# A two-layer recurrent trunk on 8 cores: units drawn from five streams by priority, waits by chunk, rope tables turned by an angle

## What was changed

1. **Planner.** Five lists in place of three: fronts (projections), dense, backs (recurrences of layer 0 and HGRN2), chains (gates and rope; S5 and glu), tables. `spread` goes. `follows` gets the dependences that the order within one list held before. `weave` first works out for each unit the longest chain of costs behind it (`chain`), and then, among the units that could begin within 0.05 us of the first one, takes the one with the longest chain, 90 less for dense units. Tables and consts no longer count from DVE's free time but like the rest.
2. **Waits per chunk.** DVE marks each of the 8 `hn` chunks; `proj` takes a list of waits, one ahead of each matmul, for the first tile that reads a norm's result and for the first tile of each `ff2` (16 waits). Nothing else in `proj` changes.
3. **Rope.** Cosine and sine are computed for block 0 alone, stored in DRAM (`ropeT`), loaded again for each later block, and turned by the block's angle: four DVE passes. ACT has no part in it after block 0.
4. **Weights ahead.** Code to cast weights early into DRAM (`cast_ahead`), driven by the list `AHEAD`, which is empty: it issues nothing.

```diff
-def spread(few, many, start=0.0, end=1.0):
...
     if kind == "rope":
-        return 0, 1.5, 6.0
+        return (0, 1.5, 6.0) if b == 0 else (0, 0, 1.2)
...
+def lag(step, u, need):
+    if step[0] == "load":
+        return 12.0
+    if need[0][0] == "norm" and need[1] == 12:
+        return -3.2 * ntiles(step[1]) / 3
+    return -1.5 if step[0] == "ff2" else 0.3
...
+    chain, after = {}, [0.0] * len(streams)
+    for i, unit in reversed(sorted_):
+        cost = work(*unit)
+        chain[unit] = max(after[i] + max(cost[0], 0.3), chain.get(unit, 0.0) + sum(cost) + 0.4)
+        after[i] = chain[unit]
+        for n in follows(*unit):
+            chain[n] = max(chain.get(n, 0.0), chain[unit])
...
-            begin = max(at_, free[2] if step[0] in ("consts", "tables") else free[0])
-            if best is None or begin < best[0] - 0.05:
-                best = begin, i, step, u, dense, at_
-        _, i, step, u, dense, t = best
+            could.append((max(t, free[0]), chain[step, u] - (90.0 if i == 1 else 0.0), t, i, step, u, dense))
+        first = min(c[0] for c in could)
+        _, _, t, i, step, u, dense = max((c for c in could if c[0] <= first + 0.05), key=lambda c: c[1])
...
         if layer == 0:
-            mixers += spread(all_of("front_r", b), all_of("back", b, "m"), 0.0, 0.9) + all_of("back", b, "r")
...
+            fronts += all_of("load", b) + all_of("norm", b, "nmix0") + all_of("qk_m", b) + all_of("vg_m", b) + all_of("front_r", b)
+            chains += all_of("gates", b) + all_of("rope", b)
+            backs += all_of("back", b, "m") + all_of("back", b, "r")
         else:
...
+            fronts += all_of("front_h", b)
+            chains += all_of("s5in", b) + all_of("s5", b) + all_of("glu", b)
+            backs += all_of("back", b, "h")
...
-    return weave([mixers, dense, tables])
+    return weave([fronts, dense, backs, chains, tables])
...
+        AHEAD = []
...
+        def first_reads(b, tag):
+
+            return [("hn", b, tag, k) for k in range(8)]
...
-            def proj(ps, key, wt, src, m=128):
+            def proj(ps, key, wt, src, m=128, wait=()):
...
                 for k in range(nk):
+                    if wait:
+                        pe.wait_ge(*at(*wait[k]))
...
-                    if c == 0:
-                        pe.wait_ge(*at("hid", b, layer, g, 15))
...
+                         wait=[("hid", b, layer, g, k) for k in range(16)] if c == 0 else ())
...
+                            c, s = turn[:, 2, i:i + 1], turn[:, 3, i:i + 1]
+                            one, other = (arg, pos) if u == 0 else (pos, arg)
...
+                            dve.tensor_scalar(view(out), base(other), s, None, ALU.mult).then_inc(*V.up())
+                            dve.wait_ge(*V.own())
+                            dve.scalar_tensor_tensor(view(out), base(one), c, view(out), ALU.mult, ALU.subtract if u == 0 else ALU.add).then_inc(*V.up())
```

More of the change, by code:

```diff
@@ L231, in follows @@
         if what == "u":
-            return [] if oc else [end("back", b, "h"), end("tables", 0, 3)]
+            p = ORDER.index((b, 1))
+            before = [] if ORDER[p - 1][1] else [end("back", ORDER[p - 1][0], "r")]
+            return [] if oc else [end("back", b, "h"), end("tables", 0, 3)] + before
         if what == "A":
@@ L245, in follows @@
         return [] if u else [(("norm", b, "nple%d" % step[2]), 12)]
+    if kind == "s5in":
+        return [end("back", b, "h")]
     return [(step, u - 1)] if u else []
+def lag(step, u, need):
[4 more added lines that the diff above has]
+    return -1.5 if step[0] == "ff2" else 0.3
 def weave(streams):
[L254 to L257, removed]
     numbered = []
@@ L264, in weave @@
             seen[step] = seen.get(step, 0) + 1
-    while len(out) < sum(len(s) for s in streams):
-        best = None
+    total = sum(len(s) for s in streams)
+    sorted_, done, place = [], set(), [0] * len(streams)
+    while len(sorted_) < total:
+        before = len(sorted_)
+        for i, stream in enumerate(numbered):
+            while place[i] < len(stream) and all(n in done for n in follows(*stream[place[i]])):
+                done.add(stream[place[i]])
+                sorted_.append((i, stream[place[i]]))
+                place[i] += 1
+        assert len(sorted_) > before, [s[k:k + 1] for s, k in zip(numbered, place)]
+    chain, after = {}, [0.0] * len(streams)
[5 more added lines that the diff above has]
+            chain[n] = max(chain.get(n, 0.0), chain[unit])
+    free, ready, place = [0.0, 0.0, 0.0], {}, [0] * len(streams)
+    banks = {True: [0.0] * 3, False: [0.0] * 2}
+    rstd, out = None, []
+    while len(out) < total:
+        could = []
         for i, stream in enumerate(numbered):
@@ L610, in cols, with chunk @@
                 return [w[:, k, hh * 128:(hh + 1) * 128] for k in range(8)]
-            def chunk(kind, b, layer, name, hh):
+            def chunk(kind, b, layer, name, hh, wait=()):
                 NT = sizes(b)[3]
@@ L617, in chunk @@
                     pe.wait_ge(*at("w", "M", b, layer, name))
-                proj(ps[:, 0:NT], (name, b, hh), cols(name, b, layer, hh), [hn[b % 2][:, k, 0:NT] for k in range(8)])
+                proj(ps[:, 0:NT], (name, b, hh), cols(name, b, layer, hh), [hn[b % 2][:, k, 0:NT] for k in range(8)], wait=wait)
                 if hh == 3:
@@ L2056, in keep @@
             def keep(ring, b, layer, name):
-                if b > 0:
+                if b > 0 or (ring == "D" and (layer, name) in AHEAD):
                     return
@@ L2339, in front_r, with cast_ahead, back @@
                         refill("M")
+                    yield
+            ahead = {layer: iter([n for l, n in AHEAD if l == layer]) for layer in range(2)}
+            def cast_ahead(layer):
+                name = next(ahead[layer], None)
+                if name is None:
+                    return
+                n, j = 2048 if name == "pp" else 4096, WD.index(name)
+                pool.dma_start(out=keepD[layer, j][:, 0:n], in_=D["wD"][layer, j][:, 0:n]).then_inc(*cast_in[layer].up())
+                mark(cast_in[layer], "ahead", layer) if name == WD[-1] else None
+            def back(b, kind):
+                for n, unit in enumerate(back_units(b)):
+                    if b == 0 and kind in "mh":
+                        cast_ahead(int(kind == "h"))
                     yield
```

163 lines of the change are left out of this document (95 added, 68 removed).

## The program it belongs to

```python
def trunk(x, p, pos, ab_state, cd_state, prm):
    h = x
    for i in range(DEPTH):                       # DEPTH = 2
        hn = rmsnorm(h, prm['norm_mix'][i])
        if i % 2 == 0: out, *st = ab_mixer(hn, pos, ...)   # mLSTM || retention (rope on q and k)
        else:          out, *st = cd_mixer(hn, ...)        # HGRN2 || S5 + GLU
        h = h + out
        hn = rmsnorm(h, prm['norm_ff'][i])
        h = h + jnp.matmul(jnp.square(jax.nn.relu(jnp.matmul(hn, prm['w_ff1'][i]))), prm['w_ff2'][i])
        gate = jax.nn.sigmoid(jnp.matmul(rmsnorm(h, prm['norm_ple'][i]), prm['w_ple_gate'][i]))
        h = h + gate * jnp.matmul(p[i], prm['w_ple_proj'][i])
    return rmsnorm(h, prm['norm_final']), ...    # and every recurrent state
def rope(x, pos):                                # half = 64
    ang = pos[:, None] * (ROPE_BASE ** (-arange(half) / half))[None, :]
    x1, x2 = x[..., :half], x[..., half:]
    return concatenate([x1 * cos(ang) - x2 * sin(ang), x1 * sin(ang) + x2 * cos(ang)])
```

## Where the time went without the edit

| | |
|---|---|
| median of 3 runs | 3004.34 us (3004.18 to 3012.05) |
| the profiled execution's own time | 3003.46 us |
| its span on the slowest core (core 7) | 3001.9 us |
| spans of all cores | 2987.8 to 3001.9 us |
| mean granted TensorE clock, core 7 | 0.862 |
| busy: PE, DVE, ACT | 72%, 55%, 41% of the span |

### Profiler output for the unedited kernel

The page is one execution under the profiler, slowest core; times in us unless marked ns, Lnnn a source line. Parts: engine busy times, 40 slices in busy tenths (PEclk is TensorE's granted clock), DMA queues, the critical chain, the costliest instruction groups (busy, mean ns, idle before and its releaser), DMA issues.

```text
span 3001.9 us, 46288 instructions; the slowest of 8 cores (2987.8 to 3001.9 us)
## 1 busy us (share of the span) xinstructions
PE 2159.7 (72%) x13392; PEld 1285.4 (43%) x13392; DVE 1639.3 (55%) x4497; ACT 1236.1 (41%) x3063; POOL 203.1 (7%) x381
## 2 busy tenths in 40 slices
PE   2435864687776789699779769699687567667767
PEld 1223442354443345355445345355454236434446
DVE  5567534566555455555456457555465446654543
ACT  3344332444433334434544454334433444432432
POOL 0000000000000000000000000000000000000000
PEclk9667987798888899899889889899799678778978
DMA  6654996654889845444335335445356445455445
GB/s 130 143 113 136 217 211 151 179 169 141 192 170 216 217 160 176 143 164 176 115 99 180 125 106 183 150 157 176 119 182 230 146 140 169 133 165 182 129 150 192
DMA packets 106613, 482.86 MB, mean 161 GB/s; under 512 B 11768, under 2 KB 45184, under 8 KB 58880
## 3 DMA queue, kind: packets, MB, share of 16 engines
q0 software_dynamic: 55824, 357.87, 42.8%
q1 hardware_dynamic: 50544, 122.04, 12.0%
HBM read 469.92 MB, written 82.05 MB: 184 GB/s over the span
## 4 chain that ended last, share of the span: by engine, by line
PE 53%; DVE 20%; ACT 10%; DMA 9%; issue 7%; DVEq 1%; SPq 0%; ACTq 0%; POOLq 0%
PE pd L570 34%; PE pb L570 11%; DMA wd<-wD 5%; DVE hn L1504 3%; DMA keepD<-wd 2%; PE pd L581 2%; DVE Usf L1348 1%; DVE ft L1614 1%; ACT junk L1197 1%; DVE h L1504 1%; PE pb L766 1%; PE po L778 1%; DVE ft L1726 1%; DVE h L1842 1%; ACT gB L1264 1%
## 5 line engine op out<-in xcount | busy, mean ns | idle before, releaser
L570 PE MATMUL pd<-hn,wd 128*128 128x384 bf16 (+1 forms) x3840 | 694.2, 338 | 144.9 <-DVE hn L1504 100.9
L570 PE MATMUL pd<-hid,wd 128*128 128x384 bf16 (+1 forms) x3072 | 530.9, 332 | 107.0 <-DVE hid L1865 52.1
L570 PEld LDWEIGHTS pd<-hn,wd 128*128 128x128 bf16 x3840 | 390.3, 103 | 404.8 <-issue 218.7
L570 PEld LDWEIGHTS pd<-hid,wd 128*128 128x128 bf16 x3072 | 307.9, 102 | 304.3 <-issue 152.2
L1307 ACT ACTIVATE rl<-pd 128x384 bf16<-128x384 f32 (+1 forms) x384 | 176.7, 482 | 343.4 <-PE pd L570 256.1
L570 PE MATMUL pb<-hn,wm 128*128 128x384 bf16 (+1 forms) x1344 | 251.3, 338 | 91.2 <-DVE hn L1504 54.6
L1842 DVE TENSOR_TENSOR h<-h,pd 128x384 f32<-128x384 f32 (+1 forms) x288 | 148.5, 528 | 230.9 <-PE pd L570 191.1
L1865 DVE TENSOR_TENSOR hid<-rl 128x384 bf16<-128x384 bf16 (+1 forms) x384 | 126.4, 344 | 260.9 <-ACT rl L1307 226.7
L2312 POOL DMA_DIRECT2D wd<-keepD x210 | 111.1, 529 | 1560.7 <-PE pd L570 1009.4
L570 PE MATMUL pb<-wm,hn 128*128 128x512 bf16 x816 | 191.8, 387 | 34.0 <-ACT gA L1064 20.6
L570 PEld LDWEIGHTS pb<-hn,wm 128*128 128x128 bf16 x1344 | 134.5, 103 | 186.6 <-issue 123.4
(11 more groups left out here) (345 smaller groups left out, 2950.5 us busy)
## 6 DMA issues: line engine op xcount, KB each, us to landing
wd<-keepD POOLq DMA_DIRECT2D x200, 1024.0 KB, 5.9
wm<-keepM POOLq DMA_DIRECT2D x65, 1024.0 KB, 6.0
wd<-wD POOLq DMA_DIRECT2D x40, 1024.0 KB, 17.6
keepD<-wd SPq DMA_DIRECT2D x40, 1024.0 KB, 14.9
wm<-wM POOLq DMA_DIRECT2D x13, 1024.0 KB, 15.5
keepM<-wm SPq DMA_DIRECT2D x13, 1024.0 KB, 11.0
h<-xT SPq DMA_DIRECT2D x40, 192.0 KB, 6.3
yT<-h SPq DMA_DIRECT2D x40, 192.0 KB, 3.0
```

The source lines that it names most:

```text
L570: pe.matmul(ps[0:m], wt[k], src[k], start=(k == 0), stop=(k == nk - 1)).then_inc(*P.up())
```

## Forecast, written ahead of the run

PE with small holes bounds most stages; DVE and ACT in turn the start; weights two dense parts. Start 8, chunk waits 58, later order 13 - 10 + 10, rope 2 - 3: 78 us less, 2925 us (8 in 10: 2850 to 3015).

## Timing with the edit

The edit saved 1.7% of the run time.

The changed kernel takes 2955.02 and 2957.11 us, against 3004.18 to 3012.05 for the kernel before; the ratio is **0.9831, interval 0.9805 to 0.9857**: 1.7% faster, about 50 us. Some runs fall in a slower state of the chip, at a lower clock on one die or both, and stay outside all comparisons; of the changed kernel two did, at 3030.37 and 3138.36 us. The forecast was 78 us less, 2925 us.

A forecast was written before the change was run, and what follows sets the result against it.

The forecast's parts named there:

- Waits per chunk: At norms and ff2, matmuls start with the first chunk: 98 us counted, 58 us gain kept, bounds 20 and 98.
- The first cut: Chunk gain times 10/12, as two of twelve dense parts are paced by weights: 98 to 82 us.
- The second: Seven tenths of the 82 us chunk gain kept, since early PE may wait for DVE at its next tile: 58 us.
- The rival by the clock: Half the chunk gain returns as later DVE waits or 1.2 GHz matmuls, 1.3 of 2.3 us; 2965 us, chance 0.17.
- The order at the start: Up to oproj (1,0): tables ahead +50, work moved -11, weights -12, norm before ple -27, rest -8; sum -8 us.
- The step that failed is the first: 27 table units instead of 16 ahead of oproj (0,0): +50 us, bounds 0 and 33 + 13 + 22 = 68.
- The order later: After the start: M-stage backs spread wider -13, later S5 in H stages +10, block 5's samples -10 us.
- the rival at 3008: S5 ends too late: tiles stick out before ple in H stages, 93 us instead of 10; 3008 us, chance 0.16.
- Rope: ACT freed of 38 us over five blocks, worth -2 us; base-table loads covered by the projections.
- their +3: ACT function-set switches rise from 91 to 93, at 1.283 us a load: 3 us more.
- the signs I had named: hn waits under 90, hid under 20; oproj (0,0) 284, ff1 331, ple 489; M stage 209, H stage 222 us.
- None of the rivals: Besides the clock and S5 cases: packs better, 2855 us, chance 0.10; no effect, 3003 us, chance 0.07.

The follow-up runs named there:

- e1: The changed kernel with the chunk waits taken back: the first matmul of a tile waits for the last chunk; ratio 1.0133 to the kernel before.
- e3: The changed kernel with 12 of 28 table units held until ff1 of (0,0) has begun; 2903.19 us, ratio 0.9634 to the kernel before.
- e4: The kernel before, old order and old waits, with only the new rope; 3048.1 us, ratio 1.0139.
- e5: The kernel before with only the new rope, its base tables stored later, in block 1's gates; ratio 1.0018.
- e6: The changed kernel with the base tables stored later, in block 1's gates; ratio 0.9836 to the kernel before.
- e7: The changed kernel with both the tables later (e3) and the store later (e5); 2903.44 us, ratio 0.9640 to the kernel before.
- e11: The kernel before with chunk waits and six table units moved from the norm ahead of ple (0,0) to between ff2 tiles; 2905.68 and 2907.68 us.
- e8: e7 with AHEAD filled: eleven layer 1 weights cast from DRAM to DRAM while (1,0) runs; 2965.24 us, ratio 0.9851 to the kernel before.

## Review

### Why the prediction was right in sign and off in its terms

The 46 us between the two profiled spans, split by the traces (before, e1, after; their core 7, 1, 1), beside the forecast:

| term | forecast | measured |
|---|---|---|
| start to `oproj` (1,0), one wait per tile (526 to 561) | -8 | +35 |
| from there to the last `ple`, one wait per tile (2463 to 2475) | -12 | +12 |
| waits per chunk | -58 | -93 |
| sum | -78 | -46 |

**Waits per chunk: right mechanism, under-sized.** The price of one place was right: 2.3 us at a norm. The full count was 98 us, and I cut it twice. The first cut, no gain in the two parts paced by weights, was wrong: both gave 7 us. The second, three tenths given back to DVE, was wrong too: 93 us came in the new order, with the tables early or later, and 80 in the old one. The waits for `h` did grow (26.1 before, 43.1 after), but they were at 41.3 in e1 as well, and so belong to the order.

**The rival by the clock: there, but small.** An M and an H stage of e1, with the columns of the windows above:

```profile
1278.00:1496.00 218.00, 178.66 (x1086) 102.67 (x1085) 114.67 (x281) 94.43 (x228) 16.64 (x31) 0.93 0.46 157
1496.00:1723.00 227.00, 180.87 (x1130) 107.18 (x1128) 136.38 (x416) 105.29 (x280) 17.30 (x32) 0.87 0.44 138
```

The granted clock is 0.93 and 0.87 here, 0.95 and 0.91 after: over a stage, the matmuls that drip in between DVE's passes did not lower it. Behind the norm of (2,0) itself they did. Three stretches of the changed kernel there, with PE's busy time, the granted clock, DMA share and GB/s: the eight spread matmuls, the tile behind them, and what follows:

```profile
1264.10:1268.10 4.00, 3.42 (x8) 0.53 0.34 144
1268.10:1271.30 3.20, 3.20 (x12) 0.52 0.00 0
1271.30:1275.00 3.70, 3.70 (x24) 1.00 0.02 4
```

The first 24 matmuls, first before, then in the changed kernel (one more, at 1264.16, stands ahead of these 23):

```profile
1273.53 6.22 PE L570 MATMUL pd<-hn,wd 128*128 128x384 bf16 x24 [6.02 <-DVE hn L1504]
1264.69 7.71 PE L613 MATMUL pd<-hn,wd 128*128 128x384 bf16 x23 [0.21 <-DVE hn L1542]
```

From DVE's first pass to the end of the 24 it is 10.8 us before and 9.0 after: of the 2.3 us won at the eighth, 0.5 has gone back at the low clock, where the rival had 1.3. The Trainium skill, "TensorE: Matmul & The Clock Gate", Part 1, has the clock throttled by default and released by activity; the trace agrees here, as the spread matmuls are followed by a stretch at 0.52.

**The order at the start: mis-sized, +30 in place of -8** (in the changed kernel, chunk waits included; +35 in e1). Step by step: `oproj` (0,0) came at +78 (forecast +50); the stretch to ff1 is 2 us shorter (11); the weight-paced stretch from ff1 to the second ff2 went from 142 to 123 us, 19 less (12); from there to `ple` 71 to 42, 29 less (27, the hole of the earlier trace rows); the rest +2 (8 less). The last but one is in the trace as one row: the norm's passes begin at 530.29 and PE's matmuls run from 532.92, where the earlier trace rows has an idle time of 33 us. The step that failed is the first, and in it the transfer of `rowp`: I allowed 13 us for one arrival and took a middle of 50 because DVE had free time. DVE's added 37 us are close to the 33 of the sum; the waits for `rowp` grew from 3.5 to 44.1 us, 38.3 of them in e3 already, without the 11 units. Split by e3, +22 came with the new order alone, where I had 22 at most for block 1's work, and +56 with the 11 units, where I had 33 + 13 at most; ACT's 8 us on the tables stood in no term. So the terms came nearly in full and more, and taking the middle was the mistake: DVE's free time is no cover where it arises from standing in order behind ACT. The upper bound missed too: +78 lies over my +68.

**The order later: wrong, +12 in place of -13 + 10 - 10.** The M stages (1,1), (2,0) are 218 us in e1 for 213 and 214: longer, not shorter. (4,0) is 295 for 291, and (4,1) 271 for 257, more than the whole +12. There PE waits longer ahead of S5's matmuls for the samples (line 796): in e1 11.3 us for ACT and 16.5 for the tables to be loaded, 27.8 together, and before 16.2. The H stage (3,0), and (2,1), went down by 5 us in e1 where I had 2 up. So S5 cost some 12 us more in (4,1) and, with PE's waits for its `ft` tiles up from 27.0 to 44.1 us over the kernel, something elsewhere, but nothing near the 93 of the rival at 3008. PE's waits moved: for the squares of a norm from 63.5 us in 21 times before to 93.6 in 25 in e1. So a planner that packs by the longest chain put the holes at other places, and the sum did not fall.

**Rope: a step missed, hidden here.** The prediction prices the two loads of the base tables and leaves out their store, with the wait ahead of it; so it stood at nothing without a reason. That wait holds all that is queued on SP, and in the old order it costs about 1.2% (e4 against e5). In the changed order it costs nothing that e6 can show. ACT's 38 us were worth as little as I said (e5: +0.2%, not -2 us). The switches came out at the 93 counted; their +3 can't be told apart.

Of the signs I had named, the waits for `hn` (49.8, under 90) and `hid` (19.9, under 20) and the M stage (209) came as written; `oproj` (0,0) (312 for 284), ff1 (368 for 331) and `ple` (0,0) (533 for 489, and over the 530 at which I called myself wrong) did not; the H stage is 214 for 222, by the chunk waits. None of the rivals came in its size: of the first the clock's part is there at 0.5 of 1.3 us, of the last the 12 us of (4,1). The forecast came near only since two mis-sized terms, 35 us too little gain and 67 us too little loss, stand against each other.

### What to carry to other kernels

A wait for the whole of something that is produced in pieces is worth splitting even where the stage seems bound by something else: count the places, take the price of one from a timeline, and discount it little (98 us counted here, 93 and 80 measured). Long chains across engines that no matmul reads for a long time (tables, here) must not be put ahead of the first dense part because an engine is free there: their cost is the chain with its transfers, not their busy time. And the transfers need something beside them that covers their way, as the old order had by its mixing. Before adding a wait to a queue that only issues transfers, list what is behind it, and what it will then meet on the way. And look at each part alone: the best version here (e3, e7) keeps 3.6%, the old order with two small edits (e11) 3.4%, while the whole change gave 1.7%.

### What the runs showed of the hardware

Eleven casts from DRAM to DRAM held up what was issued behind them: in e8 they were issued within 5.4 us, and a 1 MB load of the same queue, which lands in 6.3 us at the median in e7, came so late that PE waited 84.3 us for it. Loads from another queue were held up too: SP's 256 KB `vA<-tabE` took 66.6 us, for 6.6 in e7.

Three small loads can cost far more than their size: in e4 the rows of 256 KB, asked for 2.5 us later than before and beside 1 MB loads, took 43.5 us to land where they had taken 5.9. The wait for them was 39.6 us on ACT, 44.2 on DVE and 42.6 on PE, each engine in order behind the other.

After a tile whose eight matmuls came 0.53 us apart, the granted clock was 0.52 for the next tile and 1.00 behind it (the norm of (2,0) in the changed kernel).
